# Folding the pooling branch's group map into the input projection

### What does this kernel compute?

```python
h = _rmsnorm(x, norm_g)
proj = h @ w_in                                   # a, g_a, u, v, g_b, r_a, r_b
pa = _pool_mix(a, prev_pool, pos0).reshape(B, L, 4, 128)
pa = jnp.einsum('blgc,gcd->blgd', pa, w_pool).reshape(B, L, D_POOL) * pool_scale
y_a = (silu(g_a) * pa) @ w_a
y_b = (silu(g_b) * spatial_gate(u, layernorm(v))) @ w_b
merged = sigmoid(r_a) * y_a + sigmoid(r_b) * y_b
y = x + merged @ w_o                              # then a final rmsnorm
# further outputs: the last 15 rows of a of each prompt stream and of each sample stream, and v_hat of the samples
```

### What was edited?

w_pool acts on the channels of one group, and the pooling along time acts on each channel alone, so the two can change places: `pool(h @ W_a) @ w_pool = pool(h @ (W_a @ w_pool))`. The product `W_a @ w_pool` is made on the chip, once, from a transposed copy of the a-columns (`w_in_a_t`, laid out by the host without arithmetic), and is put where the a-columns stood in `Win`. The cached rows of the sample streams are multiplied with w_pool as well. `p` leaves all tiles. Because `a` itself no longer exists, the 15 state rows are made from 64 + 16 kept columns of h (`hTc`) and the original a-columns, which are loaded once more in the last tile.

```diff
+            def fold(g):
                 landed(wp_in)
-                pe.wait_ge(*pa_sb[ti, g])
-                pe.matmul(out=b[:, 0:t.cols], lhsT=Wp[:, g, :], rhs=pa[mean_no[ti, g] % 2][:, 0:t.cols],
-                          start=True, stop=True).then_inc(*p_ps.inc((ti, g)))
+                landed(wit_in[g])
+                for i in range(2):
+                    b = bank("fold", g, i)
+                    for k in range(4):
+                        ins = pe.matmul(out=b[:, k * P:(k + 1) * P], lhsT=WiT[g][:, (4 * i + k) * P:(4 * i + k + 1) * P],
+                                        rhs=Wp[:, g, :], start=True, stop=True)
+                    ins.then_inc(*fold_ps.inc((g, i)))
...
             def a_ga(ti, g):
                 if ti == 0:
                     b = bank("halo", g)
-                    landed(win_in[g // 2])
+                    pe.wait_ge(*fold_sb[g, 1])
...
+            def state_rows():
+                b = bank("st", 0)
+                pe.wait_ge(*hTc_sb["p"])
+                landed(wst_in[0])
+                landed(wst_in[1])
+                for kc in range(8):
+                    ins = pe.matmul(out=b[0:80, :], lhsT=hTc[:, kc, :], rhs=Wst[:, :, kc, :], start=(kc == 0),
+                                    stop=(kc == 7))
...
+            z(0, 0)
+            fold(0)
             b = bank("tails")
...
-                ins = pe.transpose(out=b[:, g * 64:(g + 1) * 64], in_=cpt[:, g * P:(g + 1) * P],
-                                   identity=identf[0:64, 0:64])
+                ins = pe.matmul(out=b[:, g * 64:(g + 1) * 64], lhsT=Wp[:, g, :], rhs=cpt[:, g, :], start=True, stop=True)
...
             u(1, 1)
+            fold(1)
             a_ga(1, 0)
-            p(0, 0)
...
             z(0, 2)
+            fold(3)
             gb(1, 2)
...
             u(0, 3)
+            fold(2)
             a_ga(1, 3)
-            p(0, 3)
...
-                merge(0, j, [(0, 2), (1, 2)] if j == 0 else ())
-                if j == 2:
-                    pe.wait_ge(*tails_s[2])
-                    state_rows("s", tails, 64)
+                merge(0, j)
...
-            def state_rows(key, buf, n):
+            def fold(g):
+                for i in range(2):
+                    act.wait_ge(*fold_ps[g, i])
+                    act.activation(out=Win[:, g // 2, 4 * i:4 * i + 4, (g % 2) * P:(g % 2) * P + P],
+                                   in_=v4(bank_of["fold", g, i][:, :]), func=AF.Copy).then_inc(*fold_sb.inc((g, i)))
...
-                out = pa[m % 2][:, 0:t.cols]
+                out = PA[m % 2][:, 0:t.cols]
                 dve.wait_ge(*signal)
                 if m >= 2:
-                    dve.wait_ge(*p_ps[MEAN[m - 2]])
+                    dve.wait_ge(*f_sb[MEAN[m - 2]])
...
             def f(ti, g):
                 t = tiles[ti]
-                dve.wait_ge(*p_ps[ti, g])
+                dve.wait_ge(*pa_sb[ti, g])
...
-                dve.scalar_tensor_tensor(out=t.fa[:, g, :], in0=bank_of["p", ti, g][:, 0:t.cols], scalar=psc_col(g),
+                dve.scalar_tensor_tensor(out=t.fa[:, g, :], in0=PA[mean_no[ti, g] % 2][:, 0:t.cols], scalar=psc_col(g),
...
-                pool.tensor_copy(out=tg, in_=tv(sl, 64, 80, True)).then_inc(*tails_s.inc(g))
...
-            load_win(C_A)
+            load(Wp, wpool_d.rearrange("g c d -> c g d"), wp_in)
+            pool.wait_ge(*set_ps["g1"])
+            load_wit(0)
...
+            load(cpt.rearrange("p g l -> p (g l)"), cpt_d[:, :], cpt_in)
             load_win(C_GA)
...
-            load(Wp[:, :, :], wpool_d.rearrange("g c d -> c g d"), wp_in)
+            load_wit(1)
...
-            load_win(C_A + 256)
+            load_wit(3)
             load_win(C_GA + 256)
+            load_wit(2)
...
+                else:
+                    pool.wait_ge(*tr_in[last % 2][3][last])
+                    pool.tensor_copy(out=hTc[:, :, 64:80], in_=tiles[last].hT[:, :, TP - H:TP]).then_inc(*hTc_sb.inc("p"))
+                    pool.wait_ge(*rb_ps[last - 1, 7])
+                    for i in range(2):
+                        load(Wst[:, i, :, :].rearrange("p k n -> p (k n)"), win_d[i, :, :], wst_in[i])
```

More of the change, by code:

```diff
@@ L63, in build_program @@
     xs_d = din("xs", [TS, D])
-    cp_d = din("cp", [60, DP])
+    cpt_d = din("cpt", [P, 256])
     vecs_d = din("vecs", [P, 13])
@@ L67, in build_program @@
     win_d = din("w_in", [18, P, 2048])
+    wint_d = din("w_in_a_t", [4, P, D])
     wpool_d = din("w_pool", [4, P, P])
@@ L99, in build_program @@
         Wo = Wof[:, :].bitcast(BF16).rearrange("p (h k n) -> p h k n", h=2, k=8)
-        Wp = sb("Wp", [P, 4, P], BF16)
         WTp = sb("WTp", [P, 4, P], BF16)
@@ L120, in build_program @@
         hTh = sb("hTh", [P, 8, H], BF16)
+        hTc = sb("hTc", [P, 8, 80], BF16)
         SL = [sb("SL%d" % i, [P, H + TP], F32) for i in range(2)]
@@ L127, in build_program @@
         ZB = [sb("ZB%d" % i, [P, TP], F32) for i in range(2)]
-        pa = [sb("pa%d" % i, [P, TP], BF16) for i in range(2)]
+        PA = [sb("PA%d" % i, [P, TP], F32) for i in range(2)]
         fa = sb("fa", [P, 4, TP], BF16)
@@ L162, in build_program @@
         lnr = Wof[:, 2048:3072]
-        cpt = Wof[0:64, 3072:3584]
+        cpt = Wof[:, 3072:3200].bitcast(BF16).rearrange("p (g l) -> p g l", g=4)
+        Wp = Wof[:, 3200:3456].bitcast(BF16).rearrange("p (g d) -> p g d", g=4)
         row0 = Wof[0:1, 3584:4096]
@@ L168, in build_program @@
         grow = mgf[0:1, 1024:2048]
+        WiT = [buf[:, lo:lo + 512].bitcast(BF16) for buf, lo in ((mgf, 1024), (mgf, 1536), (fg_row, 0), (fg_row, 512))]
+        Wst = hTf[(NTT - 2) % 2][:, :].rearrange("p (i k n) -> p i k n", i=2, k=8)
         lng_col = lambda g: cols[:, g:g + 1]
@@ L201, in build_program @@
         mean_no = {k: i for i, k in enumerate(MEAN)}
+        FOLD = [(g, i) for g in FIRST_G for i in range(2)]
         FIN = [(0, 0), (1, 0), (0, 1), (1, 1), (0, 3), (1, 3), (0, 2), (1, 2)] + steady_g
@@ L222, in build_program @@
         wp_in = sig("wp_in", [0], 16)
+        wit_in = [sig("wit_in%d" % g, [0], 16) for g in range(4)]
+        wst_in = [sig("wst_in%d" % i, [0], 16) for i in range(2)]
         grow_in = sig("grow_in", [0], 16)
@@ L229, in build_program @@
         ws_in = sig("ws_in", [0, 1], 16)
-        cpt_in = sig("cpt_in", range(4), 16)
+        cpt_in = sig("cpt_in", [0], 16)
         lng_in = sig("lng_in", [0], 16)
@@ L247, in build_program @@
         z_ps = sig("z_ps", B)
-        p_ps = sig("p_ps", FIN)
+        fold_ps = sig("fold_ps", FOLD)
         ra_ps, rb_ps, ya_ps, yb_ps = (sig(n, M) for n in ("ra_ps", "rb_ps", "ya_ps", "yb_ps"))
         o_ps = sig("o_ps", [(t, s, h) for t, s in OUT for h in range(2)])
-        st_ps = sig("st_ps", ["s", "p"])
+        st_ps = sig("st_ps", [0])
         set_act = sig("set_act", ["identb", "WTp", "WTs", "tails"])
@@ L263, in build_program @@
         rb_sb = sig("rb_sb", M)
-        st_sb = sig("st_sb", ["s", "p"])
+        st_sb = sig("st_sb", [0])
+        fold_sb = sig("fold_sb", FOLD)
         osq = sig("osq", OUT)
-        set_dve = sig("set_dve", ["ones", "neghalf", "s_ones"] + [("ib", i) for i in range(H)] + ["WT0", "WS0", "cpt0"])
+        set_dve = sig("set_dve", ["ones", "neghalf", "s_ones"] + [("ib", i) for i in range(H)] + ["WT0", "WS0"])
         grow_sb = sig("grow_sb", [0, 1])
@@ L300, in build_program @@
         sum_s = sig("sum_s", SUMS_S)
-        tails_s = sig("tails_s", FIRST_G)
+        hTc_sb = sig("hTc_sb", ["s", "p"])
         rows_s = sig("rows_s", [(s, i) for s in range(2) for i in range(2)])
@@ L337, in build_program @@
                    "gb": lambda *k: gb_sb[k], "u": lambda *k: gu_sb[k], "z": lambda *k: zb_sb[k],
-                   "p": lambda *k: f_sb[k], "ra": lambda *k: ra_sb[k], "rb": lambda *k: rb_sb[k],
+                   "fold": lambda *k: fold_sb[k], "ra": lambda *k: ra_sb[k], "rb": lambda *k: rb_sb[k],
                    "ya": lambda *k: ma_sb[k], "yb": lambda *k: mb_sb[k], "o": lambda *k: res_sb[k],
@@ L385, in w_in_group @@
                 b = bank(*key)
-                landed(win_in[c0 // 256])
+                if c0 >= C_GA:
+                    landed(win_in[c0 // 256])
                 for kc in range(8):
@@ L421, in z, with merge @@
                 ins.then_inc(*z_ps.inc((ti, g)))
-            def p(ti, g):
-                t = tiles[ti]
-                b = bank("p", ti, g)
+            def fold(g):
                 landed(wp_in)
-                pe.wait_ge(*pa_sb[ti, g])
-                pe.matmul(out=b[:, 0:t.cols], lhsT=Wp[:, g, :], rhs=pa[mean_no[ti, g] % 2][:, 0:t.cols],
-                          start=True, stop=True).then_inc(*p_ps.inc((ti, g)))
-            def merge(ti, j, mid=()):
+                landed(wit_in[g])
[5 more added lines that the diff above has]
+                    ins.then_inc(*fold_ps.inc((g, i)))
+            def merge(ti, j):
                 t = tiles[ti]
@@ L434, in merge @@
                 w_in_group(("rb", ti, j), C_RB + j * P, rb_ps)
```

(82 more changed lines are left out.)

### Where does the old version spend its time?

The page is one execution under the profiler, slowest core; times in us unless marked ns, Lnnn a source line. Parts: engine busy times, 40 slices in busy tenths (PEclk is TensorE's granted clock), DMA queues, the critical chain, the costliest instruction groups (busy, mean ns, idle before and its releaser), DMA issues.

```text
span 827.8 us, 12904 instructions; the slowest of 8 cores (824.6 to 827.8 us)
## 1 busy us (share of the span) xinstructions
PE 803.3 (97%) x4043; PEld 388.8 (47%) x4043; DVE 490.7 (59%) x791; ACT 275.2 (33%) x459; POOL 120.9 (15%) x296
## 2 busy tenths in 40 slices
PE   7799899998999999999999999999999999999996
PEld 4556347644444444444444444444444444444442
DVE  4466546657555765467655756467556856476445
ACT  4442224233423323242422423242423333242222
POOL 2652303130002101120102001110102000110001
PEclk9999999999999999999999999999999999999999
DMA  8999872660041602423051502433050502320302
GB/s 209 155 158 172 169 168 29 179 223 32 15 85 56 202 3 39 114 99 106 14 120 46 178 1 40 115 106 99 16 136 28 178 1 51 102 103 1 104 1 101
DMA packets 50946, 77.65 MB, mean 94 GB/s; under 512 B 33385, under 2 KB 33385, under 8 KB 50626
## 3 DMA queue, kind: packets, MB, share of 16 engines
q1 hardware_dynamic: 46030, 62.03, 26.0%
q0 software_dynamic: 4560, 13.76, 10.5%
q10 hardware_dynamic: 292, 1.05, 0.4%
HBM read 64.75 MB, written 18.50 MB: 101 GB/s over the span
## 4 chain that ended last, share of the span: by engine, by line
PE 83%; DVE 9%; issue 4%; ACT 1%; POOL 1%; DVEq 0%; POOLq 0%; ACTq 0%
PE ps L388 45%; PE ps L458 14%; PE ps L442 7%; PE ps L450 7%; PE ps L593 6%; DVE SU L888 5%; DVE pa L866 1%; PE ps L419 1%; PE ps L379 1%; ACT junk L703 1%; DVE fa L907 1%; POOL stats L1093 1%; PE ps L428 1%; DVE xr L937 1%; DVE xn L820 0%
## 5 line engine op out<-in xcount | busy, mean ns | idle before, releaser
L388 PE MATMUL ps<-hT,Win 128*128 128x512 bf16 (+1 forms) x2304 | 492.0, 367 | 0.0
L388 PEld LDWEIGHTS ps<-hT,Win 128*128 128x128 bf16 x2304 | 223.9, 98 | 237.5 <-issue 1.4
L917 DVE TENSOR_TENSOR SL<-ps,SL 128x512 f32<-128x512 f32 (+1 forms) x72 | 47.6, 662 | 144.3 <-PE ps L442 144.2
L1090 POOL TENSOR_SCALAR stats<-stats 128x1 f32<-128x1 f32 (+1 forms) x103 | 22.0, 213 | 636.5 <-ACT junk L626 315.9
L458 PE MATMUL ps<-Wo,mg 128*128 128x512 bf16 x512 | 111.8, 379 | 0.0
L692 ACT ACTIVATE SL<-ps 128x512 f32<-128x512 f32 (+1 forms) x72 | 41.3, 574 | 148.2 <-PE ps L388 148.1
L458 PEld LDWEIGHTS ps<-Wo,mg 128*128 128x128 bf16 x512 | 50.1, 98 | 60.2
L937 DVE TENSOR_TENSOR xr<-ps,xr 128x512 f32<-128x512 f32 x68 | 46.6, 689 | 46.3 <-PE ps L458 44.4
L442 PE MATMUL ps<-fa,Wa 128*128 128x512 bf16 x256 | 66.6, 383 | 0.4 <-DVE fa L907 0.4
L450 PE MATMUL ps<-s_bf,Wb 128*128 128x512 bf16 x256 | 66.6, 383 | 0.0
L695 ACT ACTIVATE SU<-ps 128x512 f32<-128x512 f32 (+1 forms) x72 | 41.3, 573 | 63.5 <-PE ps L388 63.5
(11 more groups left out here) (108 smaller groups left out, 551.4 us busy)
## 6 DMA issues: line engine op xcount, KB each, us to landing
xr<-xp SPq DMA_DIRECT2D x63, 512.0 KB, 8.2
yp<-xr SPq DMA_DIRECT2D x32, 512.0 KB, 2.7
Win<-w_in POOLq DMA_DIRECT2D x18, 512.0 KB, 14.7
Wo<-w_o POOLq DMA_DIRECT2D x2, 1024.0 KB, 13.7
xr<-xs SPq DMA_DIRECT2D x3, 512.0 KB, 9.9
Wa<-w_a POOLq DMA_DIRECT2D x4, 256.0 KB, 30.9
Wb<-w_b POOLq DMA_DIRECT2D x4, 256.0 KB, 31.7
ys<-xr SPq DMA_DIRECT2D x2, 512.0 KB, 3.5
```

The lines of the kernel that those rows point to most:

```text
L388: ins = pe.matmul(out=b[:, 0:t.cols], lhsT=win_w(kc, c0), rhs=t.hT[:, kc, :], start=(kc == 0), stop=(kc == 7))
L917: dve.tensor_tensor(out=sa, in0=bank_of["ya", ti, j][:, 0:n], in1=sa, op=ALU.mult).then_inc(*ma_sb.inc((ti, j)))
```

### What were the times without the change?

| what | before |
|---|---|
| median of 3 runs | 829.42 us |
| the profiled execution: own time, span | 829.64 us, 827.8 us |
| PE busy (matmul) | 803.3 us, 97% |
| DVE, ACT, POOL busy | 490.7, 275.2, 120.9 us |
| chain that ended last | PE 83%, DVE 9%, issue 4% |
| DMA busy share, 30 to 90.8 us | 1.03 |
| one later tile (253.00 to 345.06 us) | 92.06 us, PE busy 91.71 us |

### What was expected?

The prediction took TensorE to bound the kernel, busy 803.3 of 827.8 us. Its terms, -6.7 - 0.4 - 4.7 - 1.1 - 1.0 + 1.8 + 1.7, gave -10.4 us, taken as -11: 818.3 us, range 814.5 to 822.0.

### Faster or slower?

Change in run time: -1.1%.

The kernel after takes 820.76 us (median), against 829.35 us before in the same series: 8.6 us less, ratio 0.9894 with the 95% interval 0.9881 to 0.9908. The time lies in the predicted range (814.5 to 822.0 us), 2.5 us above the predicted 818.3 us. Of the five runs of the kernel after, two were in a slower state of the chip (846.86 and 980.74 us); the other three have a median of 820.50 us, and all ratios here are taken without such runs.

What follows compares the result with a forecast made beforehand.

Steps and rivals of the forecast that it cites:

- The matmuls with w_pool: Removed from TensorE's queue in all tiles: 32 full-width ones worth 6.7 us and four half-width ones about 0.4 us.
- Their waits: TensorE's waits for the pooled mean at the full-width matmuls with w_pool, claimed to vanish with them, 4.7 us.
- The forecast allowed 0.6 us for that: Modelled matmul ends hide a little of each wait, so the summed -10.4 us was taken as -11.
- Waits and matmuls add up: At the removed w_pool matmuls: 6.7 and 0.4 us of matmuls and 4.7 us of waits were summed as separate gains.
- The eight fold groups: Added to TensorE: eight groups of four 128-column matmuls, 0.22 us each group, 1.8 us; evictions on ScalarE, which has room.
- the case that was held against the forecast: In the start, with DMA engines full, each of four folds holds TensorE up 3.5 us; 14 us would bring 832 us.
- The state product: Added: one product of 8 full-width matmuls at 0.21 us each, 1.7 us; its a-columns load a whole tile before use.
- One mean of the sample tile: It took 1483 ns instead of 424 while GpSimd copied the tail; that copy goes, so 1.1 us come back.
- The wait at the first y_a: The 2.3 us wait on the sample tile does not vanish: the first tile's ya still waits for a DVE product.
- the state transposes: Two state transposes of 0.6 us each are removed, worth about 1.0 us together.
- the sum's 10.4: The gains of 6.7, 0.4, 4.7, 1.1 and 1.0 us less costs of 1.8 and 1.7 us.

### Why was the prediction right, and where it was off?

The main cause of the 8.6 us gain is that TensorE, which sets the end, no longer stops for the pooled means in the later tiles and no longer multiplies them. A later tile (one of the seven from tile 2 on) went from 92.06 to 90.68 us, all of it busy; the first of them, which waited twice for over a microsecond, from 80.29 to 76.87. From the start of v in that tile to the end of the kernel it is 10.9 us, with the new state product counted. With only the waits put back into the new kernel it took 831.83 us, with only 28 such matmuls 826.78 us, against 820.76.

Point by point:

- *The matmuls with w_pool cost 0.21 us each, those of half width half of that.* Right: 28 spare matmuls of full width put back in the later tiles cost 6.0 us, 0.215 each, and one of half width held the queue of the old kernel for 0.11 us (63.05 to 63.16 us).
- *Their waits, 4.7 us by the idle time in the rows, go with them.* Right in the mechanism, somewhat too small in size. An idle row counts from the modelled end of the matmul before, and showed 0.35 us where the distance between starts held 0.51 us. The forecast allowed 0.6 us for that; at 0.16 us for each of the eight waits of the later tiles it comes to 1.3 us, an estimate from that one wait.
- *Waits and matmuls add up.* As two parts of one removal they may be summed. As prices they may not: alone the waits cost 11.1 us and the matmuls 6.0, while both together were worth some 12 (the 10.9 us of the later tiles, plus 1.7 for the state product, less 0.4 for a state transpose). DVE's chain of window sums set when TensorE went on, and three of a tile's four matmuls ran while it would have waited anyway: without them its wait for the fourth mean grew from 0.35 to 0.97 us. Taking the matmuls out and keeping a wait at the same place would have lost more than the whole gain: 831.83 us is slower than the 829.41 us of before.
- *The eight fold groups cost 1.8 us and nothing waits for them.* Right: the two groups of a fold hold TensorE for 0.44 us (from 54.36 to the next start at 54.81 us), the four folds 1.8 us, and no wait for a load or an eviction of a fold is in the trace. So the case that was held against the forecast, TensorE held up for 3.5 us at each fold by a series of load, fold, eviction and product, did not come about.
- *The state product costs 1.7 us in the last tile.* Right: its 8 full-width matmuls have 1.9 us of records, at 0.216 us each 1.7.
- *One mean of the sample tile took 1483 ns because GpSimd copied a tail beside it; without the copy 1.1 us come back.* This step failed. The mean takes 1481 ns in the new kernel too, where the copy is gone. What stretched it were GpSimd's products for the sample rows, 1.26 us each; with these moved behind the gate products (DVE's products `fa` of mean, scale and SiLU gate) the mean took 0.42 us, in the old kernel (with its copies) as in the new.
- *The wait at the first y_a stays about as it was, less that 1.1 us.* This failed too. It grew instead, from 2.3 + 0.4 to 4.3 us. The diff moved an operand of the gate product from PSUM to SBUF, and I had not priced that. Reading PSUM, it took 0.74 us beside a running GpSimd product; reading two operands from SBUF, it took 1.75, and y_a waits for it. Behind the longer wait TensorE ran longer at its lower clock: from the first y_a to the second 7.60 us, against 6.85 in the old kernel and 5.18 without the collision.

So the start, which I had forecast at about 1 us faster (1.2 us of matmuls, 1.1 of the mean and 0.5 of the state transposes, less 1.8 for the folds), came out 2.25 us slower. That is 3.3 us worse than the sum had it, and the later tiles, 10.9 us where the sum had 9.4, gave back 1.5 of it: 8.6 us in place of the sum's 10.4. The forecast had gone 0.6 us further, to 11, for what the rows hide of the waits. So the time fell into the range in part by luck, since two errors of opposite sign met. With GpSimd's products for the sample rows moved out of the way in both kernels, the change took the time from 826.51 to 815.66 us, 10.85 us. The sum without its 1.1 us for the mean is 9.3, or 9.9 with the 0.6; so with the collision gone the change was worth about 1 us more than the rest of the forecast.

The Trainium skill's page "SBUF — State Buffer", section "Who interferes with whom", states that a DVE instruction with two SBUF inputs contends with a GpSimd instruction that reads SBUF, that one with at most one SBUF input outside the two-port modes does not, and that the loser blocks fully. The traces here agree for the gate product: 0.74 us with one input in PSUM and GpSimd's product beside it, 1.75 us with both in SBUF, 0.75 us again without GpSimd beside it.

### What carries over to other kernels?

When a change moves an operand of a DVE instruction from PSUM to SBUF, look at what GpSimd runs at that time: the instruction may get longer although its own work is the same, as the gate product did here, from 0.74 to 1.75 us. The collision was worth 2.9 us while the gate product read PSUM, and 5.1 us when it read SBUF, by what moving GpSimd's products away saved. Price a wait and the work behind it as one removal, from the distance between starts in the stretch, since the parts overlap. And before a stretched instruction is put down to a neighbour, compare their start and end times; the copy that I blamed had ended 1.4 us before the long mean began.

### What did the runs show of the hardware?

- Two engines that take turns: DVE's instructions with two SBUF operands took 1.48, 1.48 and 1.75 us beside GpSimd's 1.26 us products and 0.43, 0.42 and 0.75 us without them, and GpSimd's own later products rose as well, to 1.44 and 1.52 us.
- A wait of TensorE can cost its own length and more. After 4.27 us the eight matmuls that followed and a part of the next sixteen ran at 1.2 GHz, and 2.42 us were lost; after 1.14 us in the same place the clock stayed at 2.4 GHz. The granted clock of the stretch behind the wait, in the kernel after, with the columns of the row of one later tile above (the granted clock, as a share of 2.4 GHz, is the third number from the end):

```profile
92.70:102.00 9.30, 9.28 (x32) 3.71 (x33) 3.83 (x5) 1.20 (x2) 1.00 (x1) 0.73 0.60 192
```

and in the kernel after with the row products moved:

```profile
89.60:97.00 7.40, 7.40 (x35) 3.33 (x34) 3.43 (x6) 1.20 (x2) 5.48 (x4) 1.00 0.55 93
```
